# Tile 6's last residual rows and post-norm scratch in buffers of their own, follow-ups one step behind w_out, and the last tile's first w_out block among the up groups

**Profiler page.** The page is one execution under the profiler, slowest core; times in us unless marked ns, Lnnn a source line. Parts: engine busy times, 40 slices in busy tenths (PEclk is TensorE's granted clock), DMA queues, the critical chain, the costliest instruction groups (busy, mean ns, idle before and its releaser), DMA issues.

```text
span 1646.6 us, 25223 instructions; the slowest of 8 cores (1638.4 to 1646.6 us)
## 1 busy us (share of the span) xinstructions
PE 1566.2 (95%) x7928; PEld 719.6 (44%) x7928; DVE 689.5 (42%) x1113; ACT 549.1 (33%) x1334; POOL 536.6 (33%) x688
## 2 busy tenths in 40 slices
PE   3679999999999999899999999999999999999998
PEld 2334444444444444344444444444444444444443
DVE  3447566767576757535304223133042141230321
ACT  3346554544554545333203113022032131230320
POOL 2456566667676757321020020110200201102001
PEclk9789999999999999999999999999999999999999
DMA  7395555655656643476512021130120210301101
GB/s 186 87 178 125 142 145 157 151 154 131 164 141 153 124 102 92 167 205 222 168 70 59 16 75 39 39 90 1 64 65 10 72 48 27 102 1 51 52 1 65
DMA packets 103009, 162.23 MB, mean 99 GB/s; under 512 B 64096, under 2 KB 64096, under 8 KB 101856
## 3 DMA queue, kind: packets, MB, share of 16 engines
q1 hardware_dynamic: 100128, 132.81, 26.4%
q0 software_dynamic: 2752, 27.79, 10.0%
HBM read 125.45 MB, written 65.01 MB: 116 GB/s over the span
## 4 chain that ended last, share of the span: by engine, by line
PE 81%; DMA 5%; issue 4%; POOL 3%; DVE 3%; SPq 2%; ACT 2%; DVEq 0%; POOLq 0%; ACTq 0%
PE ps L668 13%; PE pb L562 9%; PE pa L688 7%; PE pv L668 7%; PE pt L668 7%; PE pa L689 7%; PE pb L689 6%; PE pb L688 6%; PE pa L577 5%; DMA xres<-x 4%; PE pb L470 3%; PE pa L591 2%; PE pa L592 2%; PE ps L499 2%; POOL ptmp L1174 1%
## 5 line engine op out<-in xcount | busy, mean ns | idle before, releaser
L1137 POOL TENSOR_SCALAR stats<-stats 128x1 f32<-128x1 f32 x127 | 33.4, 263 | 808.0 <-ACT tmp L862 694.3
L1108 DVE TENSOR_TENSOR act<-rl 128x512 bf16<-128x512 f32 x256 | 190.2, 747 | 220.6 <-ACT rl L847 219.5
L562 PE MATMUL pb<-hT,wmix 128*128 128x512 bf16 x1024 | 242.7, 381 | 7.6 <-ACT gt L728 6.6
L668 PE MATMUL ps<-h2T,wup 128*128 128x512 bf16 x1024 | 231.5, 379 | 0.0
L688 PE MATMUL pa<-wdn,act 128*128 128x512 bf16 x512 | 194.0, 379 | 0.0
L689 PE MATMUL pa<-wdn,act 128*128 128x512 bf16 x512 | 194.0, 379 | 0.0
L688 PE MATMUL pb<-wdn,act 128*128 128x512 bf16 x480 | 181.9, 379 | 0.0
L689 PE MATMUL pb<-wdn,act 128*128 128x512 bf16 x480 | 181.9, 379 | 0.0
L668 PEld LDWEIGHTS ps<-h2T,wup 128*128 128x128 bf16 x1024 | 100.2, 98 | 120.8
L562 PEld LDWEIGHTS pb<-hT,wmix 128*128 128x128 bf16 x1024 | 93.4, 98 | 115.5 <-issue 22.5
L728 ACT ACTIVATE gt<-pb,bug 128x512 f32<-128x512 f32 x128 | 88.4, 699 | 108.1 <-PE pb L562 102.1
(11 more groups left out here) (166 smaller groups left out, 2189.8 us busy)
## 6 DMA issues: line engine op xcount, KB each, us to landing
xres<-x SPq DMA_DIRECT2D x36, 512.0 KB, 5.3
x_d<-xres SPq DMA_DIRECT2D x32, 512.0 KB, 3.3
xb<-x_d SPq DMA_DIRECT2D x32, 512.0 KB, 3.2
y<-xb SPq DMA_DIRECT2D x31, 512.0 KB, 2.6
xin<-x SPq DMA_DIRECT2D x28, 512.0 KB, 4.6
h_d<-h2b SPq DMA_DIRECT2D x32, 256.0 KB, 2.9
s_wup<-w_up POOLq DMA_DIRECT2D x16, 512.0 KB, 6.2
s_wdn<-w_down POOLq DMA_DIRECT2D x16, 512.0 KB, 6.1
```

Of the source, the lines that this page charges most:

```text
L562: m = pe.matmul(bank[2 + i], lhsT=wmix[:, fo, c0:c0 + 128], rhs=hT[:, t % 3, k, :], start=k == 0, stop=k == 7)
L668: m = pe.matmul(bank[4 + j % 4], lhsT=wup[:, j, k, :], rhs=h2T[:, t % 2, k, :], start=k == 0, stop=k == 7)
L1108: ve.tensor_tensor(out=act[:, j, :], in0=r, in1=r, op=ALU.mult).then_inc(*inc("act", t, j))
```

**Starting point.**

- time, median of 3 runs: 1649.64 us (1647.69 to 1820.86)
- profiled execution, slowest core: 1646.6 us span (cores 1638.4 to 1646.6)
- TensorE (PE) busy: 1566.2 us, 95%
- VectorE (DVE) busy: 689.5 us, 42%
- ScalarE (ACT) busy: 549.1 us, 33%
- GpSimd (POOL) busy: 536.6 us, 33%
- chain that ended last: PE 81%, DMA 5%, issue 4%, POOL 3%, DVE 3%, SPq 2%, ACT 2%
- granted TensorE clock, mean of a core: 0.987 to 0.992

**Computes.**

```python
def reference(x, ...):
    for l in range(DEPTH):
        h = _rmsnorm(x, g_mix_pre[l])
        proj = jnp.einsum('bsd,de->bse', h, w_in[l]) + b_in[l]
        u_pool, q, k, v, gates = jnp.split(proj, IN_SPLITS, axis=-1)
        y_pool = _multiscale_pool(u_pool, w_pool[l], pool_scale[l])
        ...
        y_attn = _sliding_window_sink_attention(...)
        g = jax.nn.sigmoid(gates.astype(jnp.float32)).astype(x.dtype)
        g_pool, g_attn = g[..., :D_MODEL], g[..., D_MODEL:]
        merged = (g_pool * jnp.einsum('bsc,cd->bsd', y_pool, w_branch_pool[l])
                  + g_attn * jnp.einsum('bsc,cd->bsd', y_attn, w_branch_attn[l]))
        mix = jnp.einsum('bsd,de->bse', merged, w_out[l])
        x = x + _rmsnorm(mix, g_mix_post[l])
        h2 = _rmsnorm(x, g_mlp_pre[l])
        ff = jnp.einsum('bsf,fd->bsd',
                        jnp.square(jax.nn.relu(jnp.einsum('bsd,df->bsf', h2, w_up[l]))), w_down[l])
        x = x + _rmsnorm(ff, g_mlp_post[l])
    return x
```

**Change tried.** Residual rows 2 and 3 of tile 6 go into `xin` instead of `xres`, and tile 6's post-norm scratch (`tmp6`) lies in `up` instead of `gt`. With that the first gates of tile 7 wait for the merges of tile 6 and not for its residuals, the residual loads for tile 7's blocks 0 and 1 are issued a tile earlier, and the follow-ups of tile 6 on VectorE run one w_out block behind (they ran two behind). Chunks 2 to 4 of `wup`, which overlay `xin` and `up`, are loaded later: chunks 0 and 1 while tile 6 runs, 5 to 7 in tile 7, then 2, 3 and 4 after the stores of tile 6's rows 2 and 3. The w_out blocks of tile 7 stand ahead of up groups 2, 6, 10 and 14 instead of 0, 4, 8 and 12, and their follow-ups move with them.

```diff
@@ -205,6 +205,7 @@
     pt16 = bank16(6)
     ps_alt = pa[:, :].rearrange("p (k g n) -> p k g n", k=2, g=2)
     tmpn = gt[:].rearrange("p a b n -> p a (b n)")
+    tmp6 = up[:].rearrange("p a b -> p (a b)")[:, 0:2048].rearrange("p (a n) -> p a n", a=2)
     diffs = (diff_even, diff_odd)
     wpoolf = gt[:, 0, 0, :].rearrange("p (g c) -> p g c", g=4)
...
@@ -268,6 +269,22 @@
     def in_bank(n, c):
 
         return 2 + c % 2 if n == 0 else 4 + c % 2
+
+    def in_xin(t, b):
+
+        return t == LAST - 1 and b >= 2
+
+    def x_res(t, b):
+        return (xin if in_xin(t, b) else xres)[:, b % 2, :]
+
+    def res_loaded(t, b):
+        return "rl%d" % (b if in_xin(t, b) else b % 2)
+
+    def x1_stored(t, b):
+        return "xs%d" % (b if in_xin(t, b) else b % 2)
+
+    def post_tmp(t, b):
+        return tmp6[:, b % 2, :] if t == LAST - 1 else tmpn[:, b % 2, :]
 
     def wo_pair(t, b):
...
@@ -303,17 +320,19 @@
 
         def load_res(t, b):
 
-            if t > 0 or b >= 2:
-                before = divmod(t * 4 + b - 2, 4)
-                sp.wait_ge(*ge("xs%d" % (b % 2), *before))
+            if in_xin(t, b):
+                sp.wait_ge(*ge("h", LAST, b))
+            elif t > 0 or b >= 2:
+                before = (LAST - 1, b) if t == LAST and b < 2 else divmod(t * 4 + b - 2, 4)
+                sp.wait_ge(*ge(x1_stored(*before), *before))
                 sp.wait_ge(*ge("h2", *before))
             else:
                 sp.wait_ge(*ge("h", 1, 2 + b))
-            sp.dma_start(out=xres[:, b % 2, :], in_=x_d[rows(t, b), :]).then_inc(*inc("rl%d" % (b % 2), t, b, by=16))
+            sp.dma_start(out=x_res(t, b), in_=x_d[rows(t, b), :]).then_inc(*inc(res_loaded(t, b), t, b, by=16))
 
         def store_x1(t, b):
             sp.wait_ge(*ge("x1", t, b))
-            sp.dma_start(out=x1_d[rows(t, b), :], in_=xres[:, b % 2, :]).then_inc(*inc("xs%d" % (b % 2), t, b, by=16))
+            sp.dma_start(out=x1_d[rows(t, b), :], in_=x_res(t, b)).then_inc(*inc(x1_stored(t, b), t, b, by=16))
 
         def store_h2(t, b):
             sp.wait_ge(*ge("h2", t, b))
...
@@ -354,14 +373,11 @@
         const(gpost[:], g_mix_post.partition_broadcast(128), "c_gains", "post")
         const(gpre2[:], g_mlp_pre.partition_broadcast(128), "c_gains")
         for t in range(-1, NT):
-            if t == LAST:
-                store_x1(t - 1, 2)
-                store_h2(t - 1, 1)
-                load_res(t - 1, 3)
             if t >= 1:
                 store_x1(t - 1, 3)
                 store_h2(t - 1, 2)
-                load_res(t, 0)
+                if t < LAST:
+                    load_res(t, 0)
             if t == 0:
                 for b in range(4):
                     norm_out(2, b)
...
@@ -370,39 +386,42 @@
                 norm_back(t + 2, 3)
             if t >= 1:
                 store_h2(t - 1, 3)
-                load_res(t, 1)
+                if t < LAST:
+                    load_res(t, 1)
             if t == LAST - 1:
+                load_res(t, 2)
+                load_res(t, 3)
                 sp.wait_ge(*ge("u_mm", LAST, 3))
-                for c in range(4):
+                for c in range(2):
                     load_up(c)
             if t == LAST:
                 sp.wait_ge(*ge("ba_mm", LAST - 1, 7))
                 load_h2T(0)
                 sp.wait_ge(*ge("pv_mm", LAST, 7))
                 sp.wait_ge(*ge("diff", LAST, 3))
-                for c in range(4, 8):
+                for c in range(5, 8):
                     load_up(c)
+                for b in range(2, 4):
+                    sp.wait_ge(*ge(x1_stored(LAST - 1, b), LAST - 1, b))
+                    sp.wait_ge(*ge("h2", LAST - 1, b))
+                    load_up(b)
+                load_up(4)
                 sp.wait_ge(*ge("ba_mm", LAST, 7))
                 for c in range(5):
                     load_dn(c)
             for b in range(1, 4):
                 if 0 <= t and t + 3 < NT:
                     norm_out(t + 3, b - 1)
-                if t >= 0 and t != LAST - 1:
+                if t >= 0:
                     store_x1(t, b - 1)
-                if t == LAST - 1 and b >= 2:
-                    store_x1(t, b - 2)
                 if 0 <= t and t + 3 < NT:
                     norm_back(t + 3, b - 1)
                 if t == LAST:
                     store_h2(t, b - 1)
-                if 0 <= t < LAST - 1 and b >= 2:
+                if 0 <= t < LAST and b >= 2:
                     store_h2(t, b - 2)
-                if t >= 0 and t != LAST - 1 and b >= 2:
-                    load_res(t, b)
-                if t == LAST - 1 and b == 3:
-                    store_h2(t, 0)
-                    load_res(t, 2)
+                if t >= 0 and b >= 2:
+                    load_res(*((t + 1, b - 2) if t == LAST - 1 else (t, b)))
                 if 0 <= t and t + 3 < NT and b == 3:
                     norm_out(t + 3, 3)
         sp.wait_ge(*ge("wo_mm", LAST, 3))
...
@@ -654,12 +673,11 @@
                 if 0 <= t < LAST:
                     mix_out(t, b)
 
-        mix_out(LAST, 0)
         for t in range(NT):
             for b in range(4):
                 pe.wait_ge(*ge("h2t%d" % ((t % 2) * 4 + b), t))
             for j in range(32):
-                if t == 0 and j in (4, 8, 12):
+                if t == 0 and j in (2, 6, 10, 14):
                     mix_out(LAST, j // 4)
                 take(4 + j % 4, "relu", t, j)
                 if t == 0 and j % 4 == 0:
...
@@ -723,6 +741,8 @@
             sc.wait_ge(*ge(name + "_mm", t, fo))
             if fo >= 2:
                 sc.wait_ge(*ge("merged", t, fo - 2))
+            elif t == LAST:
+                sc.wait_ge(*ge("merged", t - 1, 6 + fo))
             elif t > 0:
                 sc.wait_ge(*ge("x1", t - 1, 2 + fo))
             sc.activation(out=gt[:, fo % 2, i, :], in_=bank[2 + i], func=AF.Tanh, scale=0.5,
...
@@ -752,15 +772,17 @@
             sc.wait_ge(*ge("wo_mm", t, b))
             if b >= 2:
                 sc.wait_ge(*ge("x1", t, b - 2))
+            elif t == LAST - 1:
+                sc.wait_ge(*ge("diff", LAST, 3))
             two = pa if wo_pair(t, b) == 0 else pb
-            sc.activation(out=tmpn[:, b % 2, :], in_=two[:, :], func=AF.Square, scale=1.0 / 32.0,
+            sc.activation(out=post_tmp(t, b), in_=two[:, :], func=AF.Square, scale=1.0 / 32.0,
                           accum_out=stat(POST, t, b, 0)).then_inc(*inc("postsq", t, b))
 
         def x1_square(t, b):
             sc.wait_ge(*ge("x1", t, b))
             if t > 0 or b >= 2:
                 sc.wait_ge(*ge("hs%d" % (b % 2), *divmod(t * 4 + b - 2, 4)))
-            sc.activation(out=h2b[:, b % 2, :], in_=xres[:, b % 2, :], func=AF.Square, scale=1.0 / 32.0,
+            sc.activation(out=h2b[:, b % 2, :], in_=x_res(t, b), func=AF.Square, scale=1.0 / 32.0,
                           accum_out=stat(MLP, t, b, 0)).then_inc(*inc("x1sq", t, b))
 
         for name, tab in (("sint", sint), ("cost", cost)):
...
@@ -788,9 +810,9 @@
             for fo in range(8):
                 if fo == 0 and t > 0:
                     post_square(t - 1, 3)
+                if fo == 0 and t == LAST:
+                    x1_square(t - 1, 2)
                 if fo == 1 and t > 0:
-                    if t == LAST:
-                        x1_square(t - 1, 2)
                     x1_square(t - 1, 3)
                 if a < NT and fo >= 2:
                     values(a, fo - 2)
...
@@ -835,10 +857,10 @@
 
         for t in range(NT):
             for j in range(32):
-                if t == 0 and j < 16 and j % 4 == 0:
+                if t == 0 and j < 16 and j % 4 == 2:
                     post_square(LAST, j // 4)
-                if t == 0 and j < 16 and j % 4 == 3:
-                    x1_square(LAST, j // 4)
+                if t == 0 and 5 <= j < 18 and j % 4 == 1:
+                    x1_square(LAST, j // 4 - 1)
                 sc.wait_ge(*ge("up_mm", t, j))
                 if j >= 3:
                     sc.wait_ge(*ge("act", t, j - 3))
...
@@ -939,18 +961,18 @@
             ve.wait_ge(*ge("postsq", t, b))
             if t == 0 and b == 0:
                 ve.wait_ge(*ge("c_gains", ""))
-            ve.tensor_tensor(out=tmpn[:, b % 2, :], in0=two[:, :], in1=gpost[:], op=ALU.mult).then_inc(*inc("mixn", t, b))
+            ve.tensor_tensor(out=post_tmp(t, b), in0=two[:, :], in1=gpost[:], op=ALU.mult).then_inc(*inc("mixn", t, b))
 
         def residual(t, b):
             ve.wait_ge(*ge("rs", POST, t, b))
             ve.wait_ge(*ge("mixn", t, b))
-            ve.wait_ge(*ge("rl%d" % (b % 2), t, b))
-            ve.scalar_tensor_tensor(out=xres[:, b % 2, :], in0=tmpn[:, b % 2, :], scalar=stat(POST, t, b, 2), in1=xres[:, b % 2, :],
+            ve.wait_ge(*ge(res_loaded(t, b), t, b))
+            ve.scalar_tensor_tensor(out=x_res(t, b), in0=post_tmp(t, b), scalar=stat(POST, t, b, 2), in1=x_res(t, b),
```

(32 more changed lines are left out.)

**Forecast.** TensorE, 95% busy, was taken to bound the kernel. Idle times of 10.1 us plus 1.57 us of clock dip gave 11.6 us; less 1.3 us staying, 10.3 us: 1649.6 - 10.3 = 1639.3 us, between 1636.0 and 1644.0.

**After the run.** Change in run time: -0.66%.

The changed kernel takes 1637.57 us (median of 4 runs, 1635.75 to 1638.73), the kernel before, timed beside it, 1647.69 us (median of 3 runs, 1647.36 to 1649.64). The ratio is 0.9934, with a 95% interval of 0.9918 to 0.9950: faster by 0.7%, or 10.9 us (8.2 to 13.5). The profiled execution has a slowest core of 1634.7 us, cores from 1630.1 to 1634.7.

What follows compares the result with a forecast made beforehand.

Steps and rivals of the forecast that it cites:

- the five idle times of TensorE: Handover from tile 6 to tile 7 and MLP start: waits of 0.95, 1.32, 3.16, 3.45 and 1.20 us, 10.1 us in all.
- 1.57 us for sixteen matmuls: After those gaps, granted clock at 0.79: sixteen matmuls took 5.18 us instead of 3.61; the dip should go.
- the 1.3 us left for what would stay: VectorE, 3.8 us per w_out block against 3.5 us of matmuls, falls behind; branch groups may wait for bank or merge.
- two causes for the waits of 3.16 and 3.45 us: Gate evictions wait for tile 6's last residuals, which share their scratch and wait for late rows of x, the last 4.17 us.
- a burden on VectorE: Per w_out block VectorE has a gain product, a residual and a norm: 1.22 + 1.28 + about 1.28 = 3.8 us.
- 1.20 us to the w_out block among the up groups: w_out block 0's 1.20 us wait for the last merge goes, hidden by two up groups.
- the 32 that the prediction counted: Matmuls in the two up groups ahead of w_out block 0, said to hide the merge wait of 1.20 us.
- the up weights loaded late would be in time: Chunks of up weights that load later have some 15 us of slack before up group 8.
- The strongest way to the other side: Six up-weight chunks queue ahead of down weights and residual rows; TensorE waits longer than the gaps removed: about 1652 us.

**Why the prediction was right, and which of its steps missed.**

**Outcome and main cause.** The prediction was 1639.3 us (1636.0 to 1644.0) and 10.3 us less than before; measured were 1637.57 us and 10.9 us less (8.2 to 13.5). The time lies 1.7 us below the forecast mostly because the kernel before, taken at 1649.6 us, had a median of 1647.69 us when both were timed. The main cause is that the last two residual rows of tile 6 no longer arrive late. To compare kernels, take each core's time from tile 6's first w_out matmul to its end, the tail: in the median of the cores 969.85 us before, 959.8 us after. With the rows loaded ahead and the w_out block moved, but scratch and order as before, it was 961.95 us, 7.9 us less, and the waits for gate evictions of 3.16 and 3.45 us had fallen to one of 0.26 us. The moved block accounts for 1.3 us of them (putting it back alone in the changed kernel cost that), so the rows bring 6.6 us. Taken out of the finished kernel alone they cost 4.5 us, still the most of any part.

**The stretch and the sum.** The prediction took the five idle times of TensorE between tile 6 and the first up groups, 10.1 us, and 1.57 us for sixteen matmuls that ran at a lower granted clock. That was the right place: after the change these waits are 0.25 and 0.29 us, the granted clock there is 1.00, and no part of the gain was given back later. The kernel after shows no new wait of TensorE between 675 and 860 us. That the forecast of 10.3 us came so close is partly luck: the core that it was read from had the largest waits for gate evictions, 6.6 us where the others had 3.8 to 5.8, and its tail shrank by 11.6 us where the median shrank by 10.05 us; the 1.3 us left for what would stay were too much, and the two work against each other.

**The idle times count a little low.** On the core that the profile before shows the tail was 11.6 us longer than after, while idle times and clock give 10.08 + 1.57 - 0.54 = 11.1 us. A matmul of 512 columns has 379 ns in the profile and the next one starts 216 ns behind it. Idle time is counted from the end of the 379 ns, so each gap costs 0.16 us more than its number. Five gaps before and two after make 3 x 0.16 = 0.5 us, which closes the sum.

**What would stay: sized too high.** The prediction left 1.3 us, since VectorE has 3.8 us of work for each w_out block that TensorE does in 3.5 us. It does fall behind, and the first gate and the first branch group do wait, but for 0.54 us in all, and no other group waits for its merge.

**Which part of the change does it: partly wrong.** The prediction named two causes for the waits of 3.16 and 3.45 us, rows of x that come late and gates that share their scratch with the residuals, and credited the change with removing both. Only the first was one. With the rows ahead and the scratch shared again the kernel took 1637.82 us and the tail was 959.75 us, the same as after. The sharing only passed the rows' lateness on, and it was not alone in that. In the kernel before, ScalarE's square of x1 of block 3 (L763) stands in its program ahead of the second gate eviction (L728) and itself waits for the late residual:

```profile
707.01 1.06 ACT L763 ACTIVATE h2b<-xres 128x1024 bf16<-128x1024 f32 x1 [5.45 <-DVE xres L948]
707.98 0.19 ACT L763 ACTIVATION_READ_ACCUMULATOR h2b<-xres 128x1 f32 x1
708.07 1.25 ACT L728 ACTIVATE gt<-pb,bug 128x512 f32<-128x512 f32 x2
```

With the scratch separate and the rows late, TensorE waited 3.1 to 3.6 us in another place: VectorE stood at a residual whose row had not landed, with the gain product that frees a bank behind it. The clock dip came back too (groups of 1.02, 1.03 and 3.62 us took 1.24, 1.91 and 4.29 us), and the tail was 4.5 us longer.

**The order of the follow-ups: a missed gain.** In the changed kernel the follow-ups run one w_out block behind, before they ran two behind. The prediction counted this only as a burden on VectorE. It is a gain. With both buffers and the old order the first two waits stayed at 1.02 and 1.32 us and the tail was 1.9 us longer. In both orders ScalarE's square of x1 stands ahead of the post-norm square of the next block, and in the old one it waits for a residual that VectorE does late; the gain product that frees TensorE's bank began at 694.21 us, 3.45 us behind TensorE's start on tile 7 at 690.76 us, where in the changed kernel it began at 691.57 us, 2.43 us behind TensorE's start at 689.14 us. With late rows the order brings more: only it and the moved block changed gave a tail of 964.6 us, 5.25 us less than before, 3.95 us of them without the block. The rows are then less late: the load of block 2's row waits for the norm and the store of block 0 and was issued 13.5 us behind the first w_out matmul instead of 17.7 us, that of block 3's row at 20.0 to 20.6 us instead of 24.3 to 25.5 us. The parts overlap, so they add up only in one sequence: 1.3 us for the block, 6.6 us for the rows, then 2.2 us for the order, and nothing for the scratch.

**The moved block, and the weights.** The prediction gave 1.20 us to the w_out block among the up groups; putting it back ahead of them cost 1.3 us in the tail. The two up groups that hide the merge are 16 matmuls, 3.45 us, and not the 32 that the prediction counted; that is still more than the wait. That the up weights loaded late would be in time held as well: the six chunks were issued from 707.9 us to 718.4 us and the slowest landed 17.4 us after its issue, so by 735.8 us at the latest, while up group 8, the first to need one of the three chunks that now come last, starts at 751.75 us.

**The strongest way to the other side**, about 1652 us from a queue of up weights ahead of down weights and rows, did not come: no wait of TensorE for a weight is in the trace.

**What stays open.** With late rows and the new order, sharing the scratch gave 1644.72 us and a tail of 964.6 us, separating it 1640.99 us and 964.3 us. The times differ by more than the tails, but the intervals of their ratios overlap, and the kernels ran on different chips. What the separate scratch would have brought in exactly the order of before, with late rows, was not measured.

**What to carry to other kernels.**

When an engine waits for a buffer that two uses share, look at why the first use is late before giving it a buffer of its own: here the separate scratch was worth 0.0 us with the rows early and 0.3 us with them late, the early load of two rows 4.5 to 6.6 us. In an engine's own program, an instruction that waits for another engine's late work holds back all behind it, so a chain that is not urgent should stand behind the step that frees the bottleneck's banks. And where cores of one execution start a stretch at different times, compare tails from a common instruction: they agreed within 0.1 us between cores that differed by 4.6 us in span.

**What the runs showed of the hardware.**

- Waits of 1.0 and 1.3 us, with 3.6 us of matmuls between them, left the granted clock at 1.00. With late rows and the scratch separate, it fell on six of the eight cores to a mean of 0.83 over 10 us after a wait of about 3.1 to 3.6 us, and on two it did not, for the same program: the two had tails of 963.3 and 963.6 us, the six 964.3 to 964.7 us. So a dip is worth about 1 us net here, and it isn't certain. The length of the last wait alone does not decide it: with late rows and the scratch shared, waits of 3.0 to 3.2 us left the clock at 1.00 on four cores, while in the kernel before one core lost it right behind a wait of 2.08 us (its next sixteen matmuls took 5.30 us).
- In the dip, a group of four matmuls of 512 columns took 1.71 us from its start to that of the next group (695.52 to 697.23 us), 0.43 us each; at full clock it is 0.86 us, 0.216 each. The ratio of two is that of the levels 1.2 and 2.4 GHz. The Trainium skill, "TensorE: Matmul & The Clock Gate", section "Wait — 56ns, not 53.3ns?", gives 426.7 ns and 215.7 ns from start to start for 512 columns; this trace agrees with both.
- The landing of a 512 KB row differed by about a microsecond between two kernels that issued it at the same time, 20.0 to 20.6 us behind tile 6's first w_out matmul: VectorE waited 2.95 to 3.24 us for it with the scratch separate and 3.7 to 4.4 us with the scratch shared. They ran on different chips; the cause is open.
